# Seven block products in place of eight for pairs of conv tiles, with per-engine job lists

### Which function is being tuned?

```python
mod = c @ w_mod + b_mod
shift, scale, gate = jnp.split(mod, 3, axis=-1)
u = layer_norm(x) * (1 + scale[:, None, :]) + shift[:, None, :]
proj = u @ w_in
z, xbc, dt_raw, sc_b, sc_c, sc_x, sc_g = jnp.split(proj, [...], axis=-1)
xbc = jax.nn.silu(causal_depthwise_conv(xbc, conv_ssm_w, conv_ssm_b))
xs, bm, cm = jnp.split(xbc, [SSM_D_INNER, SSM_D_INNER + SSM_GROUPS * SSM_STATE], axis=-1)
...
y = ssd_chunked_scan(xh * dt[..., None], dt * a_head, bm, cm)
...
y_a = y.astype(x.dtype) @ w_branch_a
v = causal_depthwise_conv(sc_c * sc_x, conv_sc_w)
y_b = (jax.nn.silu(sc_g) * sc_b * v) @ w_branch_b
gates = jax.nn.sigmoid(u @ w_gate + b_gate)
g_a, g_b = jnp.split(gates, N_BRANCH, axis=-1)
mixed = (g_a * y_a + g_b * y_b) @ w_out
return layer_norm(DN_ALPHA * x + gate[:, None, :] * mixed, ln_g, ln_b)
```

### What was edited?

The tiles 2p and 2p+1 make a pair. Its product is taken as a 2 x 2 block product: the weights in two tiles by two halves of the channels, u in two halves of the channels by two halves of the positions. The first pair keeps the plain form (`first`); the eleven others take Strassen's seven products (job M), each over 4 blocks of 128 channels. Seven operands of u are kept, four of them sums that are made once at the start; the sums of the weights are made for each pair on VectorE, in place in the buffer of raw weights. VectorE adds the products up in the four half banks and in two half-bank buffers (`snap`) before the conv taps. Weights are split in pieces of 512 columns instead of 1024. The buffers of windows and other units are merged in one ring of three (eleven in the last stage). The matmuls of dt stand in the stream of the first pair. The blocks SG, SB and GT stand after the last pair; Z stays between the pairs, each in four parts. Each engine and the queue of loads have a list of their own.

```diff
-RAW, RING = 3, 5
-TAIL_RAW = 8
...
+PIECES = 11
+TAIL_PIECES = 4
+RAWS = 3
+TAIL_RAWS = 8
+PAIRS = 12
...
-def schedule():
...
+PRODUCTS = {1: ((0, 0), 0), 2: ((0, 1), 4), 3: ((0, 1), 1), 4: ((1, 1), 6), 5: ((1, 0), 3), 6: ((0, 0), 5), 7: ((1, 0), 2)}
+
+SUMS_FOR = {1: 0, 2: 0, 3: 3, 4: 0, 5: 1, 6: 2, 7: 4}
+N_OPERANDS = 7
+SUMS_BY_POOL = (3, 6)
+
+def product_bank(p, m):
+    return {1: (0, 1), 2: (0, 0), 3: (0, 1), 4: (1, 0), 5: (1, 1), 6: (1, 0) if p == 1 else (0, 1), 7: (1, 0)}[m]
...
+PE_ORDER = order("""
+first:0 SCC:0 dtT:0 SCX:0 C:0 M:1.1 M:1.2 T:0 M:1.3 M:1.6 SCC:1 M:1.5 decay:0 SCX:1 M:1.7 Z:0.0 T:1 M:1.4 Z:0.1 C:1
+M:2.1 T:2 M:2.2 A:0 Z:0.2 Z:0.3 M:2.6 state:0 SCC:2 M:2.3 y:0 M:2.5 T:3 M:2.7 SCX:2 M:2.4 yT:0 SCC:3 M:3.1 T:4 WA:0
...
+M:11.2 A:6 Z:3.3 M:11.6 state:6 M:11.3 y:6 M:11.5 T:21 M:11.7 SCC:7 M:11.4 yT:6 SCX:7 SG:0 T:22 WA:12 SB:0 T:23 WA:13
+A:7 SG:1 state:7 qT:0 SB:1 y:7 GT:0 qT:1 yT:7 GT:2 WB:0 GT:1 gate:0 WB:1 GT:3 WB:2 WA:14 WB:3 mT:0 WA:15 WO:0 mT:1 WO:2
+WO:1 WO:3
+""")
...
@@ vector engine @@
+            def add_weights(p, step):
+                dst, first, second, op = {1: ((1, 0), (1, 0), (1, 1), ALU.add), 2: ((0, 0), (1, 0), (0, 0), ALU.subtract),
+                                          3: ((0, 1), (0, 1), (0, 0), ALU.subtract),
+                                          4: ((1, 0), (1, 1), (0, 0), ALU.subtract)}[step]
...
+                v.tensor_tensor(raw_pair[:, dst[0], dst[1], :], raw_pair[:, first[0], first[1], :],
+                                raw_pair[:, second[0], second[1], :], op).then_inc(sum_s, 1)
...
+                elif kind == "c11":
+                    dve.wait_ge(snap_s, i)
+                    wait_used(dve, ("M", (i, 2)))
+                    v.tensor_tensor(pair[0][:, 0:HALF], pair[0][:, 0:HALF], snap[:, 0, :], ALU.add).then_inc(str_s, 1)
+                elif kind == "s6":
...
+                    v.tensor_tensor(snap[:, 1, :], pair[of][:, HALF * half:HALF * (half + 1)], snap[:, 0, :], ALU.add
+                                    ).then_inc(str_s, 1)
+                elif kind == "u4":
...
+                elif kind == "c12":
+                    wait_used(dve, ("M", (i, 3)))
+                    dve.wait_ge(str_s, steps(i, 3))
+                    v.tensor_tensor(pair[0][:, HALF:SEQ], pair[0][:, HALF:SEQ], snap[:, 0, :], ALU.add).then_inc(str_s, 1)
...
@@ TensorE @@
-                elif kind == "P":
-                    wait_lo(pe, n)
-                    pe.wait_ge(conv_s, 3 * (i - 1))
-                    tile_part(n, i, 0, range(KT))
-                elif kind == "Q":
-                    tile_part(unit[("P", i)], i, 1, range(KT)).then_inc(used, 1)
+                if kind == "M":
+                    p, m = i
+                    op, (of, half) = PRODUCTS[m][1], product_bank(p, m)
+                    wait_lo(pe, n)
+                    if m == 1:
+                        pe.wait_ge(conv_s, 3 * (2 * p - 1))
+                    elif m == (3 if p == 1 else 6):
+                        pe.wait_ge(snap_s, p)
+                    elif m == (7 if p == 1 else 3):
+                        pe.wait_ge(str_s, steps(p, 2))
+                    elif m == (6 if p == 1 else 5):
+                        pe.wait_ge(conv_s, 3 * 2 * p)
+                    elif m == 4:
+                        pe.wait_ge(str_s, steps(p, 5))
+                    if p == 1 and op in (3, 5, 6):
+                        pe.wait_ge(ul_pool, UL_POOL.index((3, op)) + 1)
+                    elif p == 1 and op == 2:
+                        pe.wait_ge(ul_vec, UL_VECTOR.index((3, op)) + 1)
+                    for k in range(4):
+                        f = slice(P * k, P * (k + 1))
+                        last = three(pair[of][:, HALF * half:HALF * (half + 1)], part_of(n, 0)[:, f], part_of(n, 1)[:, f],
+                                     u7[k][:, op, 0, :], u7[k][:, op, 1, :], k == 0, k == 3)
+                    last.then_inc(used, 1)
```

More of the change, by code:

```diff
@@ new lines, with order @@
+K_ORDER = (0, 4, 1, 5, 2, 6, 3, 7)
+STEPS = 7
+PRODUCTS = {1: ((0, 0), 0), 2: ((0, 1), 4), 3: ((0, 1), 1), 4: ((1, 1), 6), 5: ((1, 0), 3), 6: ((0, 0), 5), 7: ((1, 0), 2)}
[4 more added lines that the diff above has]
+    return {1: (0, 1), 2: (0, 0), 3: (0, 1), 4: (1, 0), 5: (1, 1), 6: (1, 0) if p == 1 else (0, 1), 7: (1, 0)}[m]
+def order(text):
+    jobs = []
+    for word in text.split():
+        kind, _, numbers = word.partition(":")
+        i = tuple(int(n) for n in numbers.split("."))
+        jobs.append((kind, i if len(i) > 1 else i[0]))
+    return jobs
@@ new lines @@
+hi:152 hi:153 hi:154 tap:23 hi:155 hi:156 hi:157 hi:158 hi:159 hi:160 hi:161 hi:162 hi:163 hi:164 hi:165 silu:23 SG:0
+hi:166 hi:167 hi:168 hi:169 A:7 hi:170 hi:171 hi:172 hi:173 hi:174 hi:175 hi:176 hi:177 hi:178 hi:179 SG:1 hi:180 hi:181
+hi:182 hi:183 hi:184 hi:185 hi:186 hi:187 hi:188 rms:7 hi:189 hi:190 yT:7 hi:191 hi:192 hi:193 hi:194 hi:195 hi:196
+hi:197 hi:198 hi:199 hi:200 hi:201 hi:202 GT:0 hi:203 hi:204 GT:2 gate:0 hi:205 hi:206 GT:1 hi:207 hi:208 GT:3 mT:0 mT:1
+""")
+DVE_ORDER = order("""
@@ L114 @@
+raw:98 raw:99 raw:100 raw:101 raw:102 raw:103
+""")
 WINDOWS = ("C", "SCC", "SCX")
-N_UNITS = {"first": 2, "P": 1, "Z": 4, "SG": 4, "SB": 4, "GT": 4,
-           "WB": 2, "WA": 1, "WO": 2}
+BLOCKS = ("SG", "SB", "GT")
 WHOLE = ("WB", "WO")
-N_TFILLS = {"dt": 2, "dtT": 1, "decay": 1, "T": 2, "A": 1, "state": 1, "y": 1, "yT": 1, "qT": 1, "mT": 1, "gate": 2}
-N_OFILLS = {"C": 1, "SCC": 1, "SCX": 1, "Z": 1, "SG": 1, "SB": 1, "GT": 1, "WB": 1, "WA": 1, "WO": 1}
-def numbered():
[L124 to L134, removed]
+N_SLOTS = {"first": 4, "M": 1, "Z": 2, "WA": 2, "SG": 8, "SB": 8, "GT": 8}
@@ new lines, with o_bank_of @@
+O_BANKS |= {job: 1 for job in [("SCC", 2), ("SCX", 2), ("C", 2), ("SCC", 4), ("C", 4), ("SCX", 5), ("C", 6), ("SCC", 7)]
+            + [("WA", i) for i in (1, 5, 9)]}
+def o_bank_of(job):
+    kind, i = job
+    if job in O_BANKS:
+        return O_BANKS[job]
+    if kind == "Z":
+        return 1
+    return 0 if kind in WINDOWS + ("WA",) else None
+def numbered():
+    slot, rawn, tfill, ofill = {}, {}, {}, {}
+    n = r = t = 0
+    fills = [1, 1, 0, 0, 0, 0]
+    for job in PE_ORDER:
+        kind, i = job
+        slot[job], rawn[job], tfill[job] = n, r, t
+        n += N_SLOTS.get(kind, 0)
+        r += N_RAWS.get(kind, 0)
+        t += N_TFILLS.get(kind, 0)
+        bank = o_bank_of(job)
+        if bank is not None:
+            again = kind in WHOLE and i % 2 or kind == "Z" and i[1]
+            ofill[job] = fills[bank] - 1 if again else fills[bank]
+            fills[bank] += 0 if again else 1
+    return slot, rawn, tfill, ofill, n, r
@@ L137, in tile_kind, with ring @@
+def ring(n_all, n_tail, size, extra, extra_first):
+    own = [(n_tail + k) % size for k in range(size)]
+    more = [size + k for k in range(extra)]
+    tail = more + own if extra_first else own + more
+    place = [n % size if n < n_tail else tail[(n - n_tail) % len(tail)] for n in range(n_all)]
+    before = [max([m for m in range(n) if place[m] == place[n]], default=None) for n in range(n_all)]
+    return place, before
 def tile_kind(i):
@@ L145, in conv_tile, with build, raw_loads @@
     return 16 + g if r == 0 else 2 * g + r - 1
[L148 to L153, removed]
-    def lo_by_vector(n):
[L157 to L165, removed]
+def build(nc, x, par_in, rows_in, w_mod, w_mod_gate, w_dt, w_tiles, w_units, out):
+    jobs = PE_ORDER
+    slot, rawn, tfill, ofill, n_slots, n_raws = numbered()
+    pos = {job: k for k, job in enumerate(jobs)}
+    slots = [(job, k) for job in jobs for k in range(N_SLOTS.get(job[0], 0))]
+    raws = [(job, k) for job in jobs for k in range(N_RAWS.get(job[0], 0))]
+    tail, raw_tail_0 = slot[("SG", 0)], rawn[("SG", 0)]
+    pieces = [(n, lo) for n, (job, _) in enumerate(slots) for lo in range(2 if job[0] in ("first", "M") else 1)]
+    piece = {of: k for k, of in enumerate(pieces)}
+    piece_place, piece_before = ring(len(pieces), piece[(tail, 0)], PIECES, TAIL_PIECES, False)
+    slot_before = [max([pieces[piece_before[piece[(n, lo)]]][0] for lo in range(2)
+                        if (n, lo) in piece and piece_before[piece[(n, lo)]] is not None], default=-1)
+                   for n in range(n_slots)]
+    raw_place, raw_before = ring(n_raws, raw_tail_0, RAWS, TAIL_RAWS, True)
+    LAST = PAIRS - 1
+    def lo_by_vector(n):
+        (kind, _), k = slots[n]
+        return kind in ("Z", "WA") + BLOCKS and k % 2 == 1
     def lo_value(n):
-        return sum(lo_by_vector(m) == lo_by_vector(n) and m not in whole_units for m in range(n + 1))
+        return sum(lo_by_vector(m) == lo_by_vector(n) for m in range(n + 1))
+    def raw_loads(r):
+        return sum(raw_place[m] == raw_place[r] for m in range(r + 1))
     top = [1152]
@@ L275, in build @@
     ows = nc.alloc_psum_tensor("ows", [P, SEQ], F32)
-    ow = [ows[:, HALF * k:HALF * (k + 1)] for k in range(2)]
```

(223 more changed lines are left out.)

988 lines of the change are left out of this document (517 added, 471 removed), and 10 rows, old and new, of tables (jobs, own).

### What does the profiler show before the change?

How to read it: one execution, slowest core, us unless ns; L and a number is a source line. 1 busy time by engine, 2 the same in 40 slices (tenths; PEclk the granted TensorE clock), 3 DMA queues, 4 the chain that set the end, 5 groups by cost and what they waited for, 6 DMA issues and landing times.

```text
span 542.6 us, 6992 instructions; the slowest of 8 cores (539.7 to 542.6 us)
## 1 busy us (share of the span) xinstructions
PE 513.3 (95%) x2568; PEld 423.1 (78%) x2568; DVE 261.1 (48%) x403; ACT 231.6 (43%) x309; POOL 298.0 (55%) x427
## 2 busy tenths in 40 slices
PE   2289999999999999999999999999999999999994
PEld 0168689888888888888888888888888888888553
DVE  2889767143426055516424641464244427136635
ACT  0577676534165325434271427142723365245220
POOL 1455554865195757684691479136912585496400
PEclk9999999999999999999999999999999999999999
DMA  8999245555057532953762167234241444338981
GB/s 229 330 331 277 100 113 156 156 194 161 34 163 225 156 120 81 274 188 97 228 197 77 43 228 181 75 108 146 95 156 40 149 111 148 98 116 228 336 289 39
DMA packets 26341, 87.79 MB, mean 162 GB/s; under 512 B 2882, under 2 KB 3138, under 8 KB 26308
## 3 DMA queue, kind: packets, MB, share of 16 engines
q1 hardware_dynamic: 26308, 87.35, 51.7%
HBM read 86.81 MB, written 0.52 MB: 161 GB/s over the span
## 4 chain that ended last, share of the span: by engine, by line
PE 92%; DMA 4%; SPq 1%; DVE 1%; ACT 0%; issue 0%; DVEq 0%; ACTq 0%
PE pair L1089 15%; PE pair L1091 15%; PE pair L1090 15%; PE ows L1239 8%; PE ows L1089 5%; PE ows L1091 5%; PE ows L1090 5%; PE tbs L1294 4%; DMA w_sc<-w_mod 4%; PE tbs L1229 4%; PE ows L1114 3%; PE pair L1150 3%; PE pair L1157 1%; PE ows L1256 1%; PE tbs L1302 1%; PE tbs L1140 1%
## 5 line engine op out<-in xcount | busy, mean ns | idle before, releaser
L677 POOL TENSOR_TENSOR w_lo<-raw,w_hi 128x256 fp32r<-128x256 f32 x344 | 250.8, 767 | 181.8 <-ACT w_hi L504 181.7
L1089 PE MATMUL pair<-u,w_hi 128*128 128x512 f32 x352 | 139.8, 397 | 0.0
L1091 PE MATMUL pair<-u,w_lo 128*128 128x512 f32 x352 | 137.3, 390 | 0.0
L1090 PE MATMUL pair<-u,w_hi 128*128 128x512 f32 x352 | 137.2, 390 | 0.0
L884 DVE SCALAR_TENSOR_TENSOR cv<-pair,par,cv 128x1023 f32<-128x1023 f32 (+2 forms) x72 | 92.0, 1279 | 25.7 <-ACT cv L566 24.0
L504 ACT CAST w_hi<-raw 128x1024 fp32r<-128x1024 f32 x87 | 88.3, 1044 | 30.8 <-DMA raw<-w_units 30.4
L1091 PEld LDWEIGHTS pair<-u,w_lo 128*128 128x128 f32 x352 | 66.1, 188 | 14.0
L1089 PEld LDWEIGHTS pair<-u,w_hi 128*128 128x128 f32 x352 | 66.1, 188 | 13.4 <-issue 0.2
L1090 PEld LDWEIGHTS pair<-u,w_hi 128*128 128x128 f32 x352 | 66.2, 188 | 13.2 <-issue 0.2
L911 DVE TENSOR_TENSOR xw<-tbs,wdec 128x512 f32<-128x512 f32 x32 | 20.6, 686 | 92.0 <-PE tbs L1229 92.0
L576 ACT ACTIVATE cv<-cv 128x1024 f32<-128x1024 f32 x23 | 24.3, 1060 | 81.9 <-DVE cv L884 81.8
(11 more groups left out here) (195 smaller groups left out, 619.2 us busy)
## 6 DMA issues: line engine op xcount, KB each, us to landing
raw<-w_units SPq DMA_DIRECT2D x92, 512.0 KB, 4.3
w_win<-w_windows SPq DMA_DIRECT2D x24, 512.0 KB, 6.1
w_sc<-w_mod SPq DMA_DIRECT2D x16, 512.0 KB, 20.8
raw_tail<-w_units SPq DMA_DIRECT2D x12, 512.0 KB, 10.5
xt<-x SPq DMA_DIRECT2D x8, 512.0 KB, 11.3
wm<-w_mod_gate SPq DMA_DIRECT2D x8, 512.0 KB, 4.6
bg_row<-rows SPq DMA_DIRECT2D x3, 256.0 KB, 6.1
x_own<-x SPq DMA_DIRECT2D x1, 512.0 KB, 9.9
```

Of the source, the lines that this page charges most:

```text
L677: last = g_.tensor_tensor(lo_unit(n)[:, j, cs], raw_unit(n)[:, j, cs], hi_unit(n)[:, j, cs], ALU.subtract)
L1089: mm(bank, s_hi, m_hi, start=start, stop=False)
L1090: mm(bank, s_hi, m_lo, start=False, stop=False)
L1091: return mm(bank, s_lo, m_hi, start=False, stop=stop)
```

### How fast was the old version?

| what | value |
|---|---|
| time, median of 3 runs | 543.44 us (543.0 to 544.94) |
| span of the profiled execution, slowest core | 542.6 us |
| TensorE busy | 513.3 us (95%), 2568 matmuls |
| VectorE busy | 261.1 us (48%) |
| ScalarE busy | 231.6 us (43%) |
| GpSimd busy | 298.0 us (55%) |
| TensorE in the chain of waits | 92% |
| moved by DMA | 87.79 MB, mean 162 GB/s |

### What was expected?

The prediction took TensorE, through the starts of its matmuls, to bound the middle stage: 543.4 - 30 (matmuls saved) + 4 (stalls) + 5 (start) + 4 (end) = 526 us, 8 in 10 between 516 and 540.

### Did it help?

Slower: a run takes 2.4% more time than it did.

The changed kernel took 557.53 us (median of 4 runs, 555.85 to 559.03), the kernel before 543.97 us beside it: ratio 1.0244, 95% interval 1.0218 to 1.0269. It is 13.6 us slower, where 17 us less were forecast.

The account below looks back on a forecast made before the run.

Parts of the forecast that it names:

- TensorE bounds the middle, and a matmul there is worth 0.227 us: Middle stage, TensorE busy throughout: eleven pairs save 132 matmuls of 512 columns at 0.227 us, 30.0 us, all on the path.
- Small stalls only: Eleven pairs: other TensorE work stands between a product and the step that reads it, so stalls cost 4 us in all.
- The strongest way to a slower time: VectorE meets late producers and holds up products, 3 us per pair; crowded end waits 5 us: about 556 us; slower 0.10.
- Start, 5 us of new waits: After the first pair's stream: over twenty GpSimd operations for sums of u, partly ahead of products needing them, add 5 us.
- End, 4 us: After the last pair: gate and short-convolution blocks give GpSimd 49 us beside 44 us of matmuls, with heavy transfers: 4 us more.
- Sum: Whole kernel: 543.4 - 30 + 4 + 5 + 4 = 526 us.

### Why was the prediction wrong?

The forecast was 526 us: 30 us saved by 132 matmuls of 0.227 us, less 4 us of stalls in the middle, 5 us at the start and 4 us at the end.

**The main cause of the measured outcome** is the start: the four sums of u are made there, at once, by VectorE and GpSimd side by side, and GpSimd's half of them holds up the others. The first of the seven-product matmuls started at 92.1 us, a loss of 18.5 us beside the kernel before. With GpSimd's half of the sums left out and VectorE's operations unchanged, it started at 79.4 us and the kernel took 542.0 us, 15.5 us less: that alone is more than the 13.6 us by which the change lost. With all the sums left out it took 542.1 us, no less. Hence it is not VectorE's list that is too long.

Of the 12.7 us by which the first product came earlier, the traces put 8.0 us to VectorE being slower: its 128x512 additions took 1.69 us while GpSimd worked and 0.68 us while it didn't, and the conv of the first tile stands behind them in its list. The other 4.7 us came before, as the stream of the first pair ended earlier; in the changed kernel ScalarE, which feeds it, had waited twice 2.3 us for GpSimd's sums. No run separates the two ways. Some 5.8 us of the start's 18.5 are left even without GpSimd's half, and were not followed up.

The Trainium skill, in "SBUF — State Buffer", section "Who interferes with whom", says that a VectorE instruction with two inputs in SBUF contends with a GpSimd instruction that reads SBUF, and that one with at most one input in SBUF, outside the 2-port modes, does not. The trace agrees with both: the additions with two such inputs went from 1.69 to 0.68 us, and the conv tap, with one input in PSUM and one in SBUF, took 1.27 us in both runs.

Point by point:

- *TensorE bounds the middle, and a matmul there is worth 0.227 us*: right. Putting 132 matmuls back cost 28.7 us. But the stage gained 21.1 us, not the 26 that the sum had. The 924 matmuls of the pairs took 221.7 us, 0.240 us each, where the 1056 before took 243.1, 0.230 each. 3 us of the shortfall are the first 14 steps at the lower clock level, 1.2 us the one wait. The rest, about 5 us, is a step of 0.235 us where it had been 0.230. The traces show about 2 us of it: the first step behind another job took about 0.31 us, and the changed kernel has 51 of these among its pairs where the kernel before had 25. The remainder was not followed up.
- *Small stalls only, since the order leaves work between a product and its reader*: right, one wait of 1.2 us, in the last pair, after VectorE had itself waited 2.3 us for a load of gate rows. The strongest way to a slower time, VectorE holding up each pair, did not happen, although VectorE was busy for 268 of 351.5 us. That the time named for it, 556 us, lies near the measured 557.5 is chance.
- *Start, 5 us of new waits*: the step that failed. It priced some twenty operations of GpSimd by its mean in the kernel before (0.767 us for 128x256), and put VectorE's twelve at nothing. It left out that VectorE slows beside GpSimd, that the conv of the first tile stands behind VectorE's sums in its list, and that ScalarE stops for GpSimd's sums between the casts of the stream. The loss measured 18.5 us. Part of that is clock: the granted clock was 0.85 in 67:92 in the changed kernel; the lower level, 1.2 GHz, followed on a wait of 2.1 us and partly idle stretches.
- *End, 4 us*: also under-priced, 15.5 us measured. The 5.5 us wait was one of order, not of load: with the last tile's SiLU moved ahead of one weight cast the kernel took 551.7 us, 5.8 us less. With 7.3 MB of late loads left out, those of the gate rows among them, the 5.0 us wait for the gate rows fell to 0.3 us and the kernel took 551.8 us, 5.8 us less. That these rows come late because the transfers are crowded is argued from the traces (9.5 us to land against 4.6 before) and not shown by a run. About 4 us of the loss are left to no run.
- *Sum*: with sums, late loads and the order of the SiLU all edited, the kernel took 534.0 us, 9.8 us under the kernel before. So even without the three largest losses the change would have gained less than forecast.

### What carries over to other kernels?

When a change takes work from the bounding engine in the middle and adds preparation at the start, price the preparation where nothing yet hides it, and price elementwise work given to VectorE and GpSimd at once by rows where both are busy (here 1.7 us for a 128x512 addition instead of 0.7). An engine that runs a fixed list should have nothing that waits for a load in front of a short job on which the bounding engine depends. Work kept between the tiles also spreads its loads; here the last stage moved 247 GB/s in the mean, after a middle stage at 119.

### What did the runs show of the hardware?

- VectorE and GpSimd, both with two SBUF inputs: VectorE's addition of 128x512 took 0.68 us with GpSimd idle and 1.69 to 1.78 us beside it, its own time and another microsecond. A conv tap with one input in PSUM kept 1.27 us. GpSimd's subtraction of 128x256 went from a mean of 0.767 us in the kernel before to 0.820 us in the changed one.
- Waits have a second price in the clock: the window jobs and transposes after the 2.1 us wait took 9.7 us (76.72 to about 86.4) instead of 6.0, and the first 14 matmul steps of the seven products, after the 5.7 us wait, 6.1 us instead of 3.2. The granted clock was 0.89 in 70:80 and 0.71 in 80:100.
